# Attention in a two-layer backbone: the inverse sums go through GpSimd and one transpose, the score products change order, and weighing moves ahead of scores at twelve tiles

## The diff under test

Three edits. GpSimd copies the two inverse sums of each query into a 128 x 128 tile, 64 columns for each head, and TensorE transposes this tile once, where it made two products of a broadcast operand with the identity before. The six score products of a local tile are issued in another order: head 0 has parts of 384, 128 and 128 keys, head 1 of 256, 256 and 128. At tiles right behind turned queries and keys, the weighing of tile i-2 is issued ahead of the scores of tile i.

```diff
@@ attention
+    at += 32
+    spread = [place(at + b * P, P) for b in range(2)]
...
-    s_pr, s_ri = sem("probs"), sem("inverse_sums")
+    s_pr, s_ri, s_sp = sem("probs"), sem("inverse_sums"), sem("inverses_spread")
...
@@ gpsimd
+            for n in range(N):
+                pool.wait_ge(s_ri, n + 1)
+                if n >= 2:
+                    pool.wait_ge(s_t[2], n - 1)
+                inverses = st[n % 4][:, 6:8].unsqueeze(2).broadcast_to([P, 2, 64])
+                pool.tensor_copy(spread[n % 2].rearrange("p (h d) -> p h d", h=2), inverses).then_inc(s_sp, 1)
+            pool.wait_ge(s_sp, N)
@@ tensor: scores
-                for m in range(len(parts[0])):
-                    for h in range(2):
-                        c0, w, keys = parts[h][m]
-                        mm = pe.matmul(wide[h][:, c0:c0 + w], q[64 * h:64 * h + 64, j * P:(j + 1) * P], keys,
-                                       start=True, stop=True)
+                order = [(0, 0), (1, 0), (1, 1), (0, 1), (0, 2), (1, 2)] if local(n) else [(0, 0), (1, 0)]
+                for h, m in order:
+                    c0, w, keys = parts[h][m]
+                    mm = pe.matmul(wide[h][:, c0:c0 + w], q[64 * h:64 * h + 64, j * P:(j + 1) * P], keys,
+                                   start=True, stop=True)
@@ tensor: turn_rest
-                pe.wait_ge(s_ri, n + 1)
+                pe.wait_ge(s_sp, n + 1)
...
-                ri = st[n % 4][:, 6:8].unsqueeze(2).broadcast_to([P, 2, 64])
-                for h in range(2):
-                    mm = pe.matmul(banks[6][64 * h:64 * h + 64, 2 * P:3 * P], ri[:, h], ident[:], start=True, stop=True)
+                mm = pe.transpose(banks[6][:, 2 * P:3 * P], spread[n % 2], ident[:])
@@ tensor: order of the steps
                 if what == "tile" and keys_in_scores and i >= 1:
                     turn_probs(i - 1)
+                    if i >= 2:
+                        weigh(i - 2)
...
-                if i >= 2:
+                if i >= 2 and not keys_in_scores:
                     weigh(i - 2)
```

## The computation

```python
def neighbourhood_attention(q, k, v, k_ctx, v_ctx, rpb):
    ...
    s_loc = jnp.einsum('brqhd,brkwhd->brqhkw', qg, kb).astype(jnp.float32) * ATTN_SCALE
    s_loc = s_loc + bias.astype(jnp.float32)
    s_loc = jnp.where(col_mask[:, None, None, :], s_loc, -jnp.inf)
    s_ctx = jnp.einsum('brqhd,bkhd->brqhk', qg, k_ctx).astype(jnp.float32) * ATTN_SCALE
    s = jnp.concatenate([s_loc.reshape(bsz, rows, GRID_W, H, n_loc), s_ctx], axis=-1)
    p = jax.nn.softmax(s, axis=-1).astype(v.dtype)
    ...
    out = (jnp.einsum('brqhkw,brkwhd->brqhd', p_loc, vb)
           + jnp.einsum('brqhk,bkhd->brqhd', p_ctx, v_ctx))
```

## Baseline

| what | value |
|---|---|
| median of 3 runs | 3114.8 us (3102.4 to 3115.77) |
| span of the profiled execution | 3107.2 us |
| TensorE busy, whole span | 2994.6 us (96%) |
| VectorE, ScalarE, GpSimd busy, whole span | 1776.8, 925.3, 950.9 us |
| first layer's attention, 345 to 535 us: TensorE, VectorE, ScalarE, GpSimd busy | 178.87, 127.70, 111.37, 0.81 us |
| second layer's attention, 2000 to 2152 us: the same | 143.72, 100.11, 90.21, 0.00 us |
| TensorE's granted clock in these two stretches | 0.98, 0.98 of full speed |

### Its profile

One profiled execution on the slowest core, in us unless ns is written; L12 is line 12 of the kernel. 1 busy time (PEld: TensorE's weight loads), 2 busy tenths in 40 slices (PEclk: granted clock), 3 DMA queues, 4 the chain that ended last, 5 costly groups with the idle time before them and its releaser, 6 DMA issues. The chain is left out here.

```text
span 3107.2 us, 47146 instructions
## 1 busy us (share of the span) xinstructions
PE 2994.6 (96%) x16182; PEld 2406.0 (77%) x16183; DVE 1776.8 (57%) x2569; ACT 925.3 (30%) x1760; POOL 950.9 (31%) x559
## 2 busy tenths in 40 slices
PE   8999899999999989999998999899999998899998
PEld 6888788888888777777776888788888877666665
DVE  5473477858853576545574666365233257899540
ACT  4221365121212332222222432265122133222222
POOL 0140000002212236656674033000012213587664
PEclk9999999999999989999999999999999998999999
DMA  6122342434425447767786512242111145989753
GB/s 269 58 88 85 107 130 87 152 98 142 148 96 193 149 165 256 236 203 240 244 315 214 198 72 88 82 143 68 51 42 58 54 169 176 363 319 376 235 173 81
DMA packets 164376, 499.06 MB, mean 161 GB/s; under 512 B 30728, under 2 KB 83304, under 8 KB 139496
## 3 DMA queue, kind: packets, MB, share of 16 engines
q1 hardware_dynamic: 118152, 393.08, 34.6%
q0 software_dynamic: 17568, 59.82, 8.4%
q10 hardware_dynamic: 28512, 44.23, 4.4%
HBM read 420.96 MB, written 76.44 MB: 160 GB/s over the span
## 5 line engine op out<-in xcount | busy, mean ns | idle before, releaser
L224 PE MATMUL wide<-part,part 128*128 128x512 f32 (+2 forms) x2400 | 951.7, 397 | 19.0 <-DVEq L2721 5.9
L226 PE MATMUL wide<-part,part 128*128 128x512 f32 (+2 forms) x2400 | 928.6, 387 | 0.0
L225 PE MATMUL wide<-part,part 128*128 128x512 f32 (+2 forms) x2400 | 928.0, 387 | 0.0
L224 PEld LDWEIGHTS wide<-part,part 128*128 128x128 f32 x2400 | 453.2, 189 | 121.7 <-issue 19.6
L226 PEld LDWEIGHTS wide<-part,part 128*128 128x128 f32 x2400 | 452.9, 189 | 92.7
L225 PEld LDWEIGHTS wide<-part,part 128*128 128x128 f32 x2400 | 453.8, 189 | 89.9 <-issue 5.0
L2159 POOL TENSOR_TENSOR place<-place,place 128x512 f32 (+3 forms) x80 | 123.2, 1540 | 1013.7 <-DVE place L2106 1013.7
L224 PE MATMUL bank<-part,part 128*128 128x512 f32 (+1 forms) x964 | 350.1, 363 | 3.6 <-DVE part L3249 3.6
L3229 DVE TENSOR_TENSOR part<-place,part 128x2048 fp32r<-128x2048 f32 x118 | 342.3, 2901 | 4.0
L226 PE MATMUL bank<-part,part 128*128 128x512 f32 (+1 forms) x964 | 338.4, 351 | 0.0
L225 PE MATMUL bank<-part,part 128*128 128x512 f32 (+1 forms) x964 | 338.1, 351 | 0.0
(11 more groups left out here) (324 smaller groups left out, 3958.8 us busy)
## 6 DMA issues: line engine op xcount, KB each, us to landing
place<-in_w SPq DMA_DIRECT2D x148, 1024.0 KB, 4.9
place<-in_w SPq DMA_DIRECT2D x22, 2048.0 KB, 10.0
place<-in_ada_w ACTq DMA_DIRECT2D x72, 512.0 KB, 4.3
place<-in_w_gates SPq DMA_DIRECT2D x32, 640.0 KB, 5.0
place<-in_bias SPq DMA_DIRECT2D x96, 192.0 KB
place<-in_w_gates SPq DMA_DIRECT2D x16, 768.0 KB
place<-in_w_rows SPq DMA_DIRECT2D x5, 2048.0 KB, 9.8
h_rows<-place SPq DMA_DIRECT2D x18, 512.0 KB, 2.9
```

What stands on the lines that cost most here:

```text
L224: pe.matmul(out, left[0], right[0], start=first, stop=False)
L225: pe.matmul(out, left[0], right[1], start=False, stop=False)
L226: return pe.matmul(out, left[1], right[0], start=False, stop=last)
```

## A guess before measuring

The prediction took TensorE to bound the two attention stages. It summed 24 us saved, some 9 given back and a few lost to about 9 us faster: 3106 us, range 3092 to 3119.

## Measured

About level: a run takes 0.22% more time than it did.

The change made the kernel slower: 3117.6 us median (3107.35 to 3122.12, 20 runs) against 3109.7 us (3102.4 to 3117.25, 20 runs), a ratio of 1.0022 with a 95% interval of 1.0015 to 1.0029, or some 7 us (7.9 us between the two medians). The time lies inside the forecast range, but on the other side of the kernel before: 9 us faster was forecast, from the 3114.8 us of the three runs known then.

The account below looks back on a forecast made before the run.

Parts of the forecast that it names:

- What bounds the stage: Both attention stages: TensorE bounds them, busy 178.87 of 190 and 143.72 of 152 us; a gain must shorten its own steps.
- The score products: Score products of 64 local tiles: new issue order shortens 1.35 us by a sixth, about 0.2 us each, 13 us saved.
- The inverses: Inverses at 72 tiles: one transpose in place of four records taking 0.44 us saves 0.15 us each, 11 us.
- The early weighing: 12 tiles behind turned queries and keys: delays scores, leaves TensorE idle behind them, 0.5 to 1 us each, 6 to 12 us back.
- The trip through GpSimd: Inverses pass through a GpSimd copy, guessed at 0.4 us, which just fits before TensorE comes for it.
- late copies: Inverses through GpSimd: a few us lost in the sum where the copy comes late.
- The case for 3145 us: Strongest way to slower: the copy takes 1.3 us, TensorE stalls 0.7 us in each of 72 tiles; slower had chance 0.1.
- The sum: Whole kernel: 24 us saved, some 9 given back, a few lost to late copies: about 9 us faster, 0.3%.

## Afterwards

### Why the prediction was wrong

The main cause of the measured outcome is the weighing that went ahead of the scores at the 12 tiles behind turned queries and keys. Alone on the kernel before it cost 12 us (ratio 1.0039, 1.0027 to 1.0051); with it taken out of the change, the other two edits were 7.5 us faster than the kernel before (ratio 0.9976, 0.9966 to 0.9986). The two add up to 4.7 us slower, beside 7 us measured for the whole (4.7 to 9.0 by its interval).

Point by point:

- **What bounds the stage.** The prediction took TensorE as the bound and its steps as what counts. At steady tiles that held: taking work from TensorE shortened a step from 3.99 to 3.88 us. Behind turned keys it does not hold: there steps of 5.20 and 3.22 us stayed at that when only TensorE's work was cut, because scores, bias additions of 0.8 us for each head and next scores follow one another, in the longer step by way of ScalarE's exponentials.
- **The score products, the step that failed.** The prediction let the products for both halves of the array start in the order in which they are issued, counted an old chain of 384 + 256 + 128 columns against a new one of 640, and booked 13 us. The gain was nothing: 1.286 us from the first product to the first transpose in both kernels. In the kernel before, the third 64x256 record of a tile had already started within 0.56 us of the first record, when neither of the two 64x128 records issued ahead of it had. TensorE had started a product for one half of the array ahead of two records issued before it for the other half, and so had made the new order by itself. The Trainium skill, in "TensorE: Matmul & The Clock Gate", section "The mechanism", says the contrary, that matmuls start strictly in program order, without reordering, while weight loads can be pulled ahead of them. By that rule the gain should have been there; this case's trace disagrees with it, and the measurement decides. With all of head 0 issued ahead of head 1 only three records were passed, that time grew to 2.03 us and the kernel's to 3162.9 us (one run).
- **The inverses, a term more than twice too large.** Forecast were 0.15 us at 72 tiles, 11 us, for one transpose of the spread sums in place of two products. From the last transposes to the weighing the time fell from 0.58 to 0.42 us, 0.16 us; but the weighing until the next scores grew from 1.19 to 1.24 us, so that 0.11 us were left, and only at the 42 steps where TensorE sets the time: 4.6 us.
- **The early weighing.** Right in kind and at the upper end in size. The forecast was that it delays the scores and leaves TensorE idle behind them, for 0.5 to 1 us at each tile, 6 to 12 us. Measured were 0.53 us over the first half of turned keys and 1.25 us over the second, 10.7 us in six pairs. Ahead of the first of the two tiles' scores TensorE had waited 0.54 us, which the weighing filled; ahead of the second's it had no wait that weighing at that place could fill, so the whole weighing of 1.24 us was added to the chain.
- **The trip through GpSimd.** The inverse sums go through a GpSimd copy, which was guessed at 0.4 us and took 0.295 us. TensorE came for it 0.2 us after it ended, so it cost nothing at steady tiles, where the forecast's sum implied some 6 us for late copies. The case for 3145 us, a copy of 1.3 us, did not come about.
- **The sum.** 24 us of savings were booked where some 4.6 came; that alone turned 9 us faster into slower. With 10.7 us for the early weighing and nothing for the copy, the steps give 6.1 us slower, beside 7 us measured. That the time still fell inside the range is no merit of the mechanism: the range reached 13 us above the forecast, and the kernel before measured 3109.7 us in 20 runs where the forecast had started from 3114.8.

The clock is a rival for part of the loss. The changed kernel's profiled execution shows TensorE at 1.2 GHz for 3.4 us in each of three places behind turned keys, each behind the new idle time; the three steps took about 4.4 us longer. On average it adds little: the mean granted clock was 0.9844 over 20 runs of the changed kernel and 0.9844 over 23 runs of the kernel before, equal to within some 0.0007, which is 2 us of the span by an estimate from these numbers. With the idle time filled by products that nothing reads, no such place was seen in the profiled execution, and the ratio was 1.0013 (1.0005 to 1.0022); the early weighing alone left TensorE idle too and its profiled execution showed none either. What stays open is whether the new idle time makes the clock fall at these places more often than it would have fallen there anyway, and what part of the remaining 2 us or less that is.

### What to carry to other kernels

Before moving work ahead of a step, see whether that step starts a chain that another engine finishes: what filled the wait behind it for free can cost its full length in front, as it did here at the second of two tiles. Before booking a gain from a new order of instructions on TensorE, look at the starts of the single records, since the engine may already run products for the two halves of the array in that order. A saving on a busy engine counts only at the steps in which this engine is what ends last, here 42 of the 72 that were counted.

### What the runs showed of the hardware

- Products for one half of TensorE's array started ahead of earlier ones for the other half: two records passed in the kernel before, three with the products issued head by head (one run), where passing five would have been needed to run the heads side by side from the start.
- A 128 x 128 float32 copy with a broadcast source took 295 ns on GpSimd, and it began 0.06 us after VectorE's reciprocals ended (456.24 to 456.30).
- The new inverse, one 128 x 128 transpose, shortened its own stretch by 0.16 us and lengthened the time from the weighing to the next scores by 0.05 us. The starts of the records show where that came from: behind a transpose with 128 columns of weights, the first two records of 64-column products took 0.16 us until the next two started, later ones 0.11 us. Before, the inverses were these first records (445.40 to 445.56); in the changed kernel the weighing's are (457.33 to 457.49).
